# S5 output matmuls of two steps issued together, in four column groups of TensorE, in a hybrid decoder layer

## What was changed

The two parts of the state get more room: `hr` has two slots, used by even and odd steps, and `hm` is a list of three buffers by step (`hm_g`, `hm_m`, `hm_v`), the two new ones in memory that other tiles hold before or after. `s5_y(b, 2)` makes the outputs of steps b and b + 1: first the real parts of four tiles, in column groups 0 to 3, then the imaginary parts. It is used for steps 0 and 1, 2 and 3, 6 and 7, and stands where the output of the second step of the pair stood. Steps 4 and 5 keep one call each. `S5_FREE` gives, for each step, the number of outputs that VectorE awaits before it writes the states.

```diff
+S5_FREE = [0, 0, 1, 2, 3, 5, 6, 6]
...
+    hm_v = place("hm_v", [P, 2, TOK], F32, off[0])
...
-    hm = place("hm", [P, 2, TOK], F32, g0 + 27136)
+    hm_g = place("hm_g", [P, 2, TOK], F32, g0 + 27136)
+    hm_m = place("hm_m", [P, 2, TOK], F32, at_merged + 10400)
+
+    hm = [hm_g, hm_m, hm_g, hm_m, hm_g, hm_g, hm_g, hm_v]
...
-    hr = place("hr", [P, 2, TOK], F32, at_z + 4 * ZB)
+    hr = place("hr", [P, 2, 2, TOK], F32, at_z + 4 * ZB)
...
-        def s5_y(b):
+        def s5_y(b, count=1):
+
             bank = claim(pe, "s5_y", b)[0] if b % 2 == 0 else banks("s5_y", b)[0]
-            pe.wait_ge(*told("s5_h", b + 1))
-            for r, st in enumerate((hr, hm)):
-                for t in range(2):
-                    i = 2 * b + t
-                    q, j = i // 4, i % 4
-                    out = PS[32 * j:32 * j + 32, bank, :]
-                    ins = nc.tensor.matmul(out[:, 0:TOK], ct[:, r, q, 32 * j:32 * j + 32], st[:, t, :],
+            if count == 2:
+                banks("s5_y", b + 1)
+            pe.wait_ge(*told("s5_h", b + count))
+            for r in range(2):
+                for i in range(2 * b, 2 * b + 2 * count):
+                    q, j, step = i // 4, i % 4, i // 2
+                    state = hm[step][:, i % 2, :] if r else hr[:, step % 2, i % 2, :]
+                    ins = nc.tensor.matmul(PS[32 * j:32 * j + 32, bank, 0:TOK], ct[:, r, q, 32 * j:32 * j + 32], state,
                                            start=(r == 0), stop=(r == 1), tile_position=(0, 32 * j))
-            ins.then_inc(sem("made"), 1)
+                    if r and i % 2:
+                        ins.then_inc(sem("made"), 1)
...
-        s5_y(0)
         until(26)
         pe.wait_ge(*told("g_sq", 1))
         sums("g_var", 0, gsq, MT)
         until(30)
         s5_bu(2)
-        s5_y(1)
+        s5_y(0, 2)
...
-        until(40)
-        s5_y(2)
         until(45)
         g_mix(1)
         until(49)
...
-        s5_y(3)
+        s5_y(2, 2)
...
             until(S5_AT[b - 1] + 5)
-            s5_y(b - 1)
+            if b < 7:
+                s5_y(b - 1)
...
         until(S5_AT[7] + 5)
-        s5_y(7)
+        s5_y(6, 2)
...
-            if b:
-                dve.wait_ge(*made("s5_y", b))
+            if S5_FREE[b]:
+                dve.wait_ge(*made("s5_y", S5_FREE[b]))
```

More of the change, by code:

```diff
@@ L134 @@
     ("s5_bt", 0, (4,)), ("s5_bt", 1, (5,)), ("s5_bus", 0, (4, 5, 6, 7)), ("s5_bu", 0, (4, 5)), ("s5_bu", 1, (4, 5)),
-    ("g_mu", 0, (7,)), ("s5_y", 0, (6,)), ("g_var", 0, (7,)), ("s5_bu", 2, (4, 5)), ("s5_y", 1, (6,)),
-    ("g_tok", 0, (7,)), ("g_tok", 1, (7,)), ("s5_bu", 3, (4, 5)), ("g_mix", 0, (7,)), ("s5_y", 2, (6,)),
-    ("g_mix", 1, (7,)), ("g_ms", 0, (7,)), ("s5_y", 3, (6,)), ("h_vs", 0, (7,)), ("h_vb", 0, (4,)), ("h_vb", 1, (5,)),
+    ("g_mu", 0, (7,)), ("g_var", 0, (7,)), ("s5_bu", 2, (4, 5)), ("s5_y", 0, (6,)), ("s5_y", 1, (6,)),
+    ("g_tok", 0, (7,)), ("g_tok", 1, (7,)), ("s5_bu", 3, (4, 5)), ("g_mix", 0, (7,)), ("g_mix", 1, (7,)),
+    ("g_ms", 0, (7,)), ("s5_y", 2, (6,)), ("s5_y", 3, (6,)), ("h_vs", 0, (7,)), ("h_vb", 0, (4,)), ("h_vb", 1, (5,)),
     ("h_vb", 2, (4,)), ("h_vb", 3, (5,)), ("h_vb", 4, (4,)), ("h_vb", 5, (5,)), ("h_vb", 6, (4,)), ("h_vb", 7, (5,)),
@@ L1898, in s5_step @@
             br, bi = PS[:, 4:6, 0:SEQ], PS[:, 4:6, SEQ:2 * SEQ]
-            hr_, hm_ = hr[:, :, 0:SEQ], hm[:, :, 0:SEQ]
+            hr_, hm_ = hr[:, b % 2, :, 0:SEQ], hm[b][:, :, 0:SEQ]
             t1, t2 = rnd[:, :, :], tmp2[:, :, :]
@@ L1930, in s5_step @@
             do(V.tensor_tensor(hm_, gi[:, :, :], gr[:, :, :], ALU.add))
-            do(V.tensor_copy(hr[:, :, SEQ:TOK], hs[:, 0, :, 2 * b:2 * b + 2].rearrange("p b i -> p i b")))
-            then(V.tensor_copy(hm[:, :, SEQ:TOK], hs[:, 1, :, 2 * b:2 * b + 2].rearrange("p b i -> p i b")))
+            do(V.tensor_copy(hr[:, b % 2, :, SEQ:TOK], hs[:, 0, :, 2 * b:2 * b + 2].rearrange("p b i -> p i b")))
+            then(V.tensor_copy(hm[b][:, :, SEQ:TOK], hs[:, 1, :, 2 * b:2 * b + 2].rearrange("p b i -> p i b")))
             tell(dve, "s5_h", 1)
             more()
-            do(V.tensor_copy(sf[:, 0, 2 * b:2 * b + 2], hr[:, :, SEQ - 1]))
-            do(V.tensor_copy(sf[:, 1, 2 * b:2 * b + 2], hm[:, :, SEQ - 1]))
+            do(V.tensor_copy(sf[:, 0, 2 * b:2 * b + 2], hr[:, b % 2, :, SEQ - 1]))
+            do(V.tensor_copy(sf[:, 1, 2 * b:2 * b + 2], hm[b][:, :, SEQ - 1]))
             if b + 2 < 8:
```

## The computation

```python
# h: complex state of 32 groups x 64, after the scan over the tokens
y = jnp.einsum('ghp,blgp->blgh', c_re.astype(f32), hr) - jnp.einsum('ghp,blgp->blgh', c_im.astype(f32), hi)
y = y.reshape(B, L, -1) + d.astype(f32) * uf.reshape(B, L, -1)
g = jax.nn.gelu(y)
out = g * jax.nn.sigmoid(g @ w_glu.astype(f32) + b_glu.astype(f32))
```

## Where the time went without the edit

| | |
|---|---|
| median of 3 runs | 1722.55 us (1721.48 to 1728.35) |
| the profiled execution's own time | 1723.02 us |
| its span in the trace | 1721.2 us |
| granted TensorE clock, mean | 0.997 |
| PE busy | 1705.2 us (99%) |
| PEld (weight loads) busy | 1652.4 us (96%) |
| DVE (VectorE) busy | 1077.7 us (63%) |
| ACT (ScalarE) busy | 797.8 us (46%) |
| POOL (GpSimd) busy | 139.9 us (8%) |

### One profiled run, no edit

How to read it: one execution, slowest core, us unless ns; L and a number is a source line. 1 busy time by engine, 2 the same in 40 slices (tenths; PEclk the granted TensorE clock), 3 DMA queues, 4 the chain that set the end, 5 groups by cost and what they waited for, 6 DMA issues and landing times.

```text
span 1721.2 us, 33399 instructions
## 1 busy us (share of the span) xinstructions
PE 1705.2 (99%) x13814; PEld 1652.4 (96%) x13814; DVE 1077.7 (63%) x1271; ACT 797.8 (46%) x894; POOL 139.9 (8%) x148
## 2 busy tenths in 40 slices
PE   9999999999999999999999999999999999999998
PEld 8999888899999999999999999999999999999997
DVE  7888787756557666455587785444444444454755
ACT  6654544556444444344354554444344443333433
POOL 7200000000012555000000000000000000000000
PEclk9999999999999999999999999999999999999999
DMA  8565567776657878666555556555555555555552
GB/s 263 151 209 159 148 203 246 227 234 207 213 154 240 285 245 259 182 184 179 176 174 182 177 167 196 181 177 179 182 182 177 179 181 183 182 174 184 181 175 87
DMA packets 309558, 329.75 MB, mean 192 GB/s; under 512 B 12223, under 2 KB 289987, under 8 KB 309188
## 3 DMA queue, kind: packets, MB, share of 16 engines
q1 hardware_dynamic: 308044, 326.59, 61.1%
q10 hardware_dynamic: 1400, 1.54, 0.3%
HBM read 322.31 MB, written 5.77 MB: 191 GB/s over the span
## 4 chain that ended last, share of the span: by engine, by line
PE 95%; DMA 1%; DVE 1%; ACT 1%; POOL 1%; issue 0%; SPq 0%; DVEq 0%; ACTq 0%; POOLq 0%
PE ps L1145 15%; PE ps L1146 15%; PE ps L784 15%; PE ps L1144 15%; PE ps L785 15%; PE ps L786 14%; DMA w_in_ring<-in_w_in 1%; PE ps L854 1%; PE ps L1033 1%; PE ps L833 0%; PE ps L822 0%; DVE w_split L1657 0%; PE ps L807 0%; PE ps L800 0%; PE ps L889 0%
## 5 line engine op out<-in xcount | busy, mean ns | idle before, releaser
L2343 DVE TENSOR_TENSOR w_lo<-w_raw,w_hi 128x1024 fp32r<-128x1024 f32 x264 | 322.9, 1225 | 325.9 <-ACT w_hi L1541 322.9
L1657 DVE TENSOR_TENSOR w_split<-w_in_ring,w_split 128x1024 fp32r<-128x1024 f32 x276 | 352.8, 1283 | 238.8 <-ACT w_split L1245 228.9
L784 PE MATMUL ps<-xh,w_split 128*128 128x264 f32 x1680 | 482.5, 287 | 3.2 <-DVE w_split L1657 3.1
L1541 ACT ACTIVATE w_hi<-w_raw 128x1024 fp32r<-128x1024 f32 x264 | 279.3, 1060 | 440.1 <-PE ps L1146 435.3
L785 PE MATMUL ps<-xl,w_split 128*128 128x264 f32 x1680 | 478.5, 285 | 0.0
L786 PE MATMUL ps<-xh,w_split 128*128 128x264 f32 x1680 | 477.1, 284 | 0.0
L1245 ACT ACTIVATE w_split<-w_in_ring 128x1024 fp32r<-128x1024 f32 x276 | 291.0, 1059 | 357.1 <-DMA w_in_ring<-in_w_in 264.7
L784 PEld LDWEIGHTS ps<-xh,w_split 128*128 128x128 f32 x1680 | 316.3, 188 | 21.8 <-issue 14.9
L1145 PE MATMUL ps<-x1l,w_hi 128*128 128x264 f32 x1152 | 328.0, 285 | 0.0
L1146 PE MATMUL ps<-x1h,w_lo 128*128 128x264 f32 x1152 | 327.2, 284 | 0.0
L1144 PE MATMUL ps<-x1h,w_hi 128*128 128x264 f32 x1152 | 326.2, 283 | 0.0
(11 more groups left out here) (492 smaller groups left out, 2157.7 us busy)
## 6 DMA issues: line engine op xcount, KB each, us to landing
w_in_ring<-in_w_in SPq DMA_DIRECT2D x210, 512.0 KB, 3.7
w_raw<-in_w_ffn_up SPq DMA_DIRECT2D x176, 512.0 KB, 3.5
w_raw<-in_w_ffn_down SPq DMA_DIRECT2D x88, 512.0 KB, 3.3
kv<-in_cache_k SPq DMA_DIRECT2D x64, 258.0 KB, 3.7
w_in_ring<-in_w_branch SPq DMA_DIRECT2D x32, 512.0 KB, 4.2
kv<-in_cache_v SPq DMA_DIRECT2D x64, 256.0 KB, 3.7
w_in_ring<-in_w_out SPq DMA_DIRECT2D x32, 512.0 KB, 3.3
x_t<-in_x SPq DMA_DIRECT2D x8, 264.0 KB, 6.2
```

What stands on the lines that cost most here:

```text
L784: nc.tensor.matmul(out, w_split[:, slot, 0, c], right_h[:, k, :], start=first, stop=False)
L1541: A_(w_hi[:, n % RING2, :], raw[:, n % RING2, :], ACT.Copy).then_inc(sem("hi2"), 1)
L1657: V.tensor_tensor(w_split[:, slot, 1, :], w_in_ring[:, slot, 1, :], w_split[:, slot, 0, :], ALU.subtract).then_inc(sem("lo_done"), 1)
L2343: V.tensor_tensor(w_lo[:, n % RING2, :], raw[:, n % RING2, :], w_hi[:, n % RING2, :], ALU.subtract).then_inc(sem("lo2"), 1)
```

## On the chip

Change in run time: -0.2%.

The changed kernel takes 1720.33 us (median of 12 runs, 1717.87 to 1723.13) against 1722.83 us for the kernel before (median of 12 runs, 1720.83 to 1728.35): a ratio of 0.998, 95% interval 0.9971 to 0.999, so 2.5 us less, between about 1.7 and 5.0 us. The profiled execution took 1720.78 us, with a span of 1718.8 us.

What follows compares the result with a forecast made beforehand. TensorE was taken to bound the kernel where the change acts. Three joined pairs at 0.99 us give back 3.0 us, part lost at a VectorE wait: 1722.55 - 2.8 = 1719.8 us, within 1717.8 to 1722.6.

Steps and rivals of the forecast that it cites:

- what bounds this part: From 60 to 340 us, TensorE, 95% of the chain, one 1.5 us wait; work taken off shortens the run almost one for one.
- what a call for four tiles costs: S5 output calls for joined steps: 0.52 us for one part of four tiles, 1.03 us for both parts.
- what a removed call gives back: Joined S5 outputs: a pair of steps falls from 2.02 us to about 1.03; three pairs give back 3.0 us.
- the part lost at VectorE: At TensorE's one wait after 200 us: 2.0 us are saved ahead, part lost if VectorE limits; 0.2 us taken off.
- TensorE would lose at VectorE all that it gained: At VectorE's split weights: TensorE, 2 us earlier, waits its gain away; with the ring delay 1724 us, no separate chance.
- the joined calls would delay a later slot of the ring of weights: Joined outputs ahead of TensorE's next weights delay a later slot by 1 to 2 us; part of 1724 us, no separate chance.
- VectorE waiting less for the state buffers: At the state buffers: waits get easier; as the experiments' rival, buffers and waits alone give about 1720.3 us; no chance given.
- fewer calls are the gain: Experiments' rival at the S5 output calls: only three calls' fixed cost is saved, 2.5 us apart with ninefold matmuls; no chance.

## Afterwards

### Why the prediction was right, and where its terms were off

The forecast was 1719.8 us, no change beyond 0.5%, from a saving of 3.0 us on TensorE less 0.2 us lost at a wait for VectorE. 1720.33 us was measured, 2.5 us under the kernel before. That it lies so near is partly luck: where the change acts it gave back 3.44 us, more than forecast, and the median shows less of it, for the most part by the clock.

**The main cause.** TensorE makes the S5 outputs of four tiles side by side in four groups of 32 columns, in the array time of two tiles. A call for four tiles takes 1.03 us to the next weight product where one for two tiles took 1.01. With the same calls and matmuls, but the four tiles on two column groups, it takes 1.90 us, and on one 3.68. Over the stretch from the first product of chunk 12 to that of chunk 161 of the weights, at full clock, TensorE takes 518.54 us before and 515.10 after, 3.44 us less. With two column groups it takes 517.77: 2.67 us of the 3.44 are the four groups, and 0.77 are the three calls that are gone. The Trainium skill says the same in TensorEngine Tiling (Array Packing), Key Properties, where tiles of the array operate independently and matmuls in different ones run in parallel; from one group to four the call shortened 3.6 times here.

**Right: what bounds this part, and what a call for four tiles costs.** The chain of waits had TensorE at 95% and one wait of 1.5 us among 280. In that stretch, time taken off TensorE came out in full. The cost of four tiles was scaled from a unit of the attention's values, which runs four matmuls of 512 columns in four groups in 1.00 us: 1.03 us was forecast and 1.03 measured. That was partly luck: the fixed part was scaled with the columns, which makes it too small, and counted for each of the two parts (real and imaginary), which makes it too large again. With every call's matmuls issued nine times in a row, each extra pass cost 0.89 us, for four tiles as for two. So a matmul of 264 columns takes 0.446 us in its group, and 1.03 - 0.89 = 0.14 us come once a call.

**Mis-sized: what a removed call gives back, 3.0 us for three where 3.44 were measured.** The forecast took a call as the distance from its start to the next weight product, 1.01 us. A call that stands alone between weight products, as that of step 2 did, also starts 0.2 us after the product ahead of it, where 0.12 is the pace, and the second product behind it comes after 0.23. Its removal was worth 1.23 us. That of step 0, which stood between full-width sums and a weight product, was worth the same to 0.03 us. Only for step 6, whose call stood behind the products that make the next step's inputs, was it 1.01. The Trainium skill (TensorEngine Tiling (Array Packing), Key Properties) says that a change of the tiling mode drains TensorE; the 0.1 us at each edge agrees, though no run here parts a drain from other costs of the edge.

**Wrong: the part lost at VectorE.** 0.2 us were taken off, as TensorE would arrive earlier at its one wait for the split weights after 200 us. The wait is 1.47 us in both traces, at 219.8 us before and 219.3 after, though TensorE had gained 2.4 us by then, counted from chunk 12. VectorE came to that place earlier by as much. With the kernel before and every call's matmuls issued nine times, TensorE came there some 29 us later, at 248.7 us, and waited 1.47 us again. So this wait moves with TensorE; which step ties VectorE to it stays open.

**Not in the sum: the clock.** The median fell by 2.5 us, less than the 3.44 of the stretch. In the two profiled executions the changed kernel reached chunk 12 1.97 us later than the kernel before. 1.53 us of it come from the first two chunks, 7.47 us instead of 5.94: part of them ran at 1.2 GHz, behind a first wait of 2.1 us, where the kernel before had full clock behind a wait of 1.7 us. Behind the stretch the changed one gained 0.91 us, nearly all between 590 and 625 us, where the kernel before has short waits. That is not the change's either: with the matmuls of a call issued tile by tile, the changed kernel had these waits too. 3.44 - 1.97 + 0.91 = 2.38 us is the difference of the spans.

At equal mean clock the difference is nearly the full one: at 0.997 the changed kernel took 1719.0 to 1719.9 us (four runs), the kernel before 1722.05 to 1722.85 (twelve runs of two other sessions), 3.2 us apart on average. Whether the changed kernel falls to 1.2 GHz more often, or its twelve runs happened to, is open: its mean clock was 0.996 or less in six of twelve runs, and that of the kernel before in four of nineteen in one session and in six of thirteen in another. The kernel with the new buffers and VectorE's later waits, but the eight old calls, took 1726.59 us, 4 us more than the kernel before, with a stretch of 518.57, the same as before; its mean clock was 0.996 or less in seven of nine runs, against the four of nineteen of its own session. With the calls going tile by tile it was so in six of eleven, with two column groups in two of ten. That the new buffers or waits bring these falls on is neither shown nor ruled out.

**The rivals.** That TensorE would lose at VectorE all that it gained, or that the joined calls would delay a later slot of the ring of weights, did not come about: from 60 to 340 us TensorE has one wait of 1.47 us in both traces. That the gain comes from VectorE waiting less for the state buffers is ruled out: buffers and waits alone left the stretch at 518.57 us. That fewer calls are the gain holds for 0.77 us of 3.44. With every call's matmuls issued nine times, the kernel before took 1779.49 us and the changed one 1753.66 (one run each), 25.8 us apart, where the cost of calls alone would have left 2.5.

### What to carry to other kernels

Where TensorE is the limit, matmuls with 32 columns of weights are worth gathering until four of them, on four different groups of columns, stand together: the second pair of tiles was nearly free (0.02 us here), and it is a buffer or two that has to be paid for it. Price a small call that stands alone between full matmuls from the product ahead of it to the second product behind it, less two steps of the usual pace, not from its own start: 1.23 us against 1.01 here. For an effect of a few microseconds in a run whose clock changes, compare the distance between two fixed instructions around the change, in a stretch at full clock; here it repeated to about 0.1 us where whole runs spread over 5 or more.

### What the runs showed of the hardware

- The column groups do not wait for each other in program order. With the matmuls issued tile by tile (real, imaginary, next tile), all halves of the real parts started between 108.08 and 108.36 us and the imaginary ones from 108.55 on, and the stretch took 515.19 us against 515.10. So within such a call the order of the matmuls did not matter.
- A wait of about 2 us in the middle of the kernel can cost half clock behind it. All eight traces have a 2.0 us wait for the first weights of the feed-forward part, at 925 us or, with longer calls, later. In three of them (the kernel before, the changed one, and the buffers and waits alone) TensorE then ran at 1.2 GHz for a time: in the changed one the clock is 0.91 from 920 to 940 us, and 15.2 us pass from the first product after the wait to that of four chunks on. In the five others it did not (tile by tile: 1.00, 13.7 us). The kernel with two column groups fell so behind a wait of 1.9 us at 581 us (0.66 from 583 to 588 us), the others there did not. One such stretch is worth 1.5 us, nearly half of what this change gives back. The Trainium skill (TensorE: Matmul & The Clock Gate, The HAM clock gate) tells of the same two levels and of a fall after the engine has been idle. These traces agree in both; which executions fall stays open.
